# A decoder layer on eight cores: a two-level tree of programs, no blocks, one output behind the branches

**Trace summary.** One profiled execution on the slowest core, in us unless ns is written; L12 is line 12 of the kernel. 1 busy time (PEld: TensorE's weight loads), 2 busy tenths in 40 slices (PEclk: granted clock), 3 DMA queues, 4 the chain that ended last, 5 costly groups with the idle time before them and its releaser, 6 DMA issues.

```text
span 464.5 us, 5671 instructions; the slowest of 8 cores (425.3 to 464.5 us)
## 1 busy us (share of the span) xinstructions
PE 277.0 (60%) x1956; PEld 128.5 (28%) x1956; DVE 221.0 (48%) x635; ACT 107.0 (23%) x337; POOL 102.3 (22%) x135
## 2 busy tenths in 40 slices
PE   0166577679989968887513764445454555544454
PEld 0046466557744415533301110000010000000000
DVE  0026468773374504239889973333333333333333
ACT  0036978454463112022122110000000000000000
POOL 0127000017000000005640023333232333333230
PEclk9988678875597988999865995555555555555556
DMA  0838587358342999944999978988988899999954
GB/s 12 257 88 253 209 292 241 95 148 234 83 103 63 216 279 414 422 198 175 358 323 341 346 264 262 267 264 247 286 254 274 244 267 272 259 266 252 256 166 165
DMA packets 20852, 109.35 MB, mean 235 GB/s; under 512 B 2752, under 2 KB 4256, under 8 KB 10688
## 3 DMA queue, kind: packets, MB, share of 16 engines
q0 software_dynamic: 9504, 67.11, 46.7%
q1 hardware_dynamic: 10880, 41.45, 28.4%
q10 hardware_dynamic: 416, 0.18, 0.2%
HBM read 108.42 MB, written 0.26 MB: 234 GB/s over the span
## 4 chain that ended last, share of the span: by engine, by line
DMA 42%; issue 5%; POOL 4%; PE 3%; DVE 2%; another core or an unknown queue 0%; POOLq 0%; ACT 0%; DVEq 0%
DMA arena<-in_peer_uv_dram,arena 42%; POOL arena L1986 4%; PE ps L1822 1%; PE ps L1773 1%; POOL arena L1992 0%; DVE arena L1886 0%; PE ps L1783 0%; DVE arena L1885 0%; DVE arena L1879 0%; DVE arena L1964 0%; PE ps L1794 0%; PE ps L2108 0%; DVE arena L1887 0%; DVE arena L1889 0%
## 5 line engine op out<-in xcount | busy, mean ns | idle before, releaser
L1822 PE MATMUL ps<-arena 128*64 128x512 f32 x256 | 110.5, 956 | 116.2 <-DVE arena L1952 116.2
L1959 DVE CUSTOM_DVE_ANT_0 arena<-arena 128x1024 f32<-128x1024 f32 x64 | 78.4, 1226 | 116.5 <-DMA arena<-in_peer_uv_dram,arena 116.3
L1986 POOL DMA_INDIRECT arena<-in_peer_uv_dram,arena x62 | 74.8, 1207 | 251.5 <-DVE arena L1908 96.9
L1822 PEld LDWEIGHTS ps<-arena 128*64 128x64 f32 x256 | 19.7, 188 | 207.5 <-issue 207.5
L1865 ACT ACTIVATE arena<-arena 128x1 f32<-128x1 f32 x64 | 13.0, 203 | 198.2 <-DVE arena L1959 198.2
L557 PE MATMUL ps<-arena 128*128 128x65 f16 (+2 forms) x408 | 26.8, 237 | 13.6 <-DVE arena L1313 12.6
L557 PEld LDWEIGHTS ps<-arena 128*128 128x128 f16 (+1 forms) x408 | 24.7, 117 | 16.2 <-issue 10.2
L1313 DVE SCALAR_TENSOR_TENSOR arena<-arena 128x1024 f16<-128x1024 f32 (+1 forms) x18 | 20.4, 1135 | 12.6 <-ACT arena L1061 12.6
L1689 POOL TENSOR_TENSOR arena<-arena,consts 128x128 f32<-128x128 f32 x20 | 8.5, 452 | 60.3 <-PE ps L606 51.7
L1952 DVE TENSOR_SCALAR arena<-consts,arena 128x64 f32<-128x64 f32 x64 | 19.9, 311 | 0.0
L905 PE MATMUL ps<-arena 128*64 128x512 f32 x64 | 17.2, 659 | 3.9 <-DMA arena<-in_w_gate_dram 3.9
(11 more groups left out here) (332 smaller groups left out, 381.5 us busy)
## 6 DMA issues: line engine op xcount, KB each, us to landing
arena<-in_w_in_dram SPq DMA_DIRECT2D x18, 512.0 KB, 4.8
arena<-in_w_gate_dram SPq DMA_DIRECT2D x16, 512.0 KB, 5.6
arena<-in_w_q_dram SPq DMA_DIRECT2D x8, 1024.0 KB, 14.8
arena<-in_w_out_dram SPq DMA_DIRECT2D x8, 512.0 KB, 15.3
arena<-in_mla_w_o_dram SPq DMA_DIRECT2D x4, 512.0 KB, 5.7
arena<-in_rw_w_o_dram SPq DMA_DIRECT2D x4, 512.0 KB, 6.0
arena<-in_peer_uv_dram,arena POOLq DMA_INDIRECT x66, 7.4
arena<-in_w_ukv_dram SPq DMA_DIRECT2D x2, 512.0 KB, 3.9
```

Of the source, the lines that this page charges most:

```text
L1822: last = pe.matmul(ps[HALF[b], 5 + b], weights[:, j % 4], rows[s][:, D + b * T:D + (b + 1) * T], start=False, stop=j == PICKS - 1)
L1959: dve.tensor_tensor_reduce(junk, rows[s][:, 0:D], xrep, 1.0, 0.0, ALU.mult, ALU.add, dots[:, j:j + 1]).then_inc(dot_done, 1)
L1986: pool.indirect_dma_start(rows[s], None, io["peer_uv"], bass.IndirectOffsetOnAxis(ap=index[:, j:j + 1], axis=0)).then_inc(row_ld[s], 16)
```

**Starting point.**

| | us |
|---|---|
| median of 3 runs | 463.53 (462.76 to 464.07) |
| profiled execution | 466.37 |
| span of its slowest core, core 5 | 464.5 |

**Computes.**

```python
def reference(x, positions, ...):                    # x (1, 512, 1024) float32
    xn = rms_norm(h, norm1_w)
    p_rw, q_down, kv_down, k_pe_raw, g_a, g_b = jnp.split(xn @ w_in, offs, axis=-1)
    y_a = rwkv7_branch(p_rw, ...)                    # delta-rule scan over all earlier tokens, 8 heads of 64
    y_b = mla_branch(q_down, kv_down, k_pe_raw, ...) # causal attention, 8 heads
    mixed = jax.nn.sigmoid(g_a) * y_a + jax.nn.sigmoid(g_b) * y_b
    h = h + mixed @ w_out
    return h + peer_ffn(rms_norm(h, norm2_w), ...)

def peer_ffn(hn, ...):                               # per token: 8 heads x 16 experts of 16384
    ...                                              # two top-16 lists of 128 keys, top 16 of their 256 sums
    u = peer_u[idx]
    act = jax.nn.gelu(jnp.einsum("td,ted->te", x_blk, u), approximate=False)
    return jnp.einsum("te,ted->td", g * act, peer_v[idx])
```

**Patch.** The chain of nested branches becomes a tree of two levels. The blocks are gone: an engine's functions follow one another, and only semaphores order the engines (a wait on `cleared`, set when the trunk's semaphores are cleared, stands in the trunk's tail now). Some semaphores are merged. The output copies and stores leave the peer phase and stand once, behind the branches. With 256 tokens three gathers are in flight, not four. TensorE's first products wait on a merged semaphore. The diff, without the change of indentation:

```diff
+def runs_on(engine):
+
+    return lambda body: body(engine)
...
-    with nc.Block() as block:
...
-        @block.tensor
+    @runs_on(nc.tensor)
         def _(pe):
...
-            pe.wait_ge(warm_ready, 1)
+        pe.wait_ge(pad_ready, 1)
             for cols in (T, T, T // 2):
                 pe.matmul(ps[:, 0, 0:cols], warm[:, 0:P], warm[:, 0:cols], start=True, stop=True)
...
+        pe.wait_ge(k.cleared, 1)
             for side, bank_ in ((0, 3), (1, 6)):
...
                     if side == 1 and i == 1:
-                        pe.wait_ge(k.hw_ready, 1)
+                    pe.wait_ge(k.h_dve, k.H_DVE["hw0"])
                         k.turn_h(pe, 0).then_inc(k.hT_done, 1)
...
     rows = early + [k.view(kb, [2 * D]) for kb in (106, 122, 90, 162.25, 114, 146.25, 130, 186.25, 170.25)]
     NROWS = len(rows)
-    in_flight = {P: 2, 2 * P: 4}.get(k.window)
+    in_flight = {P: 2, 2 * P: 3}.get(k.window)
...
                     if l == 0 and i == 2:
-                        pe.wait_ge(k.hw_ready, 2)
+                    pe.wait_ge(k.h_dve, k.H_DVE["hw1"])
                         k.turn_h(pe, 1).then_inc(k.hT_done, 1)
...
-            pe.wait_ge(k.cleared, 1)
             queries(0)
...
-                    if b == 0 and j == PICKS - 1:
-                        last.then_inc(first_summed, 1)
+                if j == PICKS - 1:
+                    last.then_inc(k.summed, 1)
+            if j < PICKS - 1:
                 last.then_inc(row_used, 1)
...
-            act.wait_ge(first_summed, 1)
-            act.activation(y_out[HALF[0]], ps[HALF[0], 5], ACT.Copy).then_inc(y_ready[0], 1)
-            act.wait_ge(y_ready[0], 1)
-            act.dma_start(io["out"][:, 0:T], y_out[HALF[0]]).then_inc(k.stored, 16)
...
-            dve.wait_ge(row_used, PICKS)
-            dve.tensor_copy(y_out[HALF[1]], ps[HALF[1], 6]).then_inc(y_ready[1], 1)
...
+def output(nc, k, io):
+
+    y_out = k.view(36, [T])
+
+    @runs_on(nc.scalar)
+    def _(act):
+        act.wait_ge(k.summed, 1)
+        act.activation(y_out[HALF[0]], k.ps[HALF[0], 5], ACT.Copy).then_inc(k.y_ready[0], 1)
+        act.wait_ge(k.y_ready[0], 1)
+        act.dma_start(io["out"][:, 0:T], y_out[HALF[0]]).then_inc(k.stored, 16)
+
+    @runs_on(nc.vector)
+    def _(dve):
+        dve.wait_ge(k.summed, 2)
+        dve.tensor_copy(y_out[HALF[1]], k.ps[HALF[1], 6]).then_inc(k.y_ready[1], 1)
+
+    @runs_on(nc.sync)
+    def _(sp):
+        sp.wait_ge(k.y_ready[1], 1)
             sp.dma_start(io["out"][:, T:], y_out[HALF[1]]).then_inc(k.stored, 16)
             sp.wait_ge(k.stored, 32)
...
         free = nc.snapshot_sems()
         place = nc.values_load(io["place"], min_val=0, max_val=3)
+        with nc.If(place > 1):
         with nc.If(place == 3):
             program("four", 4 * P)
         nc.restore_sems(free)
         with nc.Else():
-            with nc.If(place == 2):
                 program("three", 3 * P)
             nc.restore_sems(free)
             with nc.Else():
-                with nc.If(place == 1):
-                    program("two", 2 * P)
+            with nc.If(place == 0):
+                program("one", P)
                 nc.restore_sems(free)
                 with nc.Else():
-                    program("one", P)
+                program("two", 2 * P)
+        output(nc, k, io)
```

More of the change, by code:

```diff
@@ new lines, in phase_trunk @@
+    S = lambda names: map(k.sem, names.split())
+    x_ld, w_ld, gate_ld, w_out_ld = ([k.sem(f"{name}{s}") for s in range(n)] for name, n in (
+        ("x_ld", KT // 2), ("w_ld", NRAW), ("gate_ld", KT), ("w_out_ld", KT // 2)))
+    w_first_ld, pos_ld = [k.sem(f"w_first_ld{n}") for n in range(2)], k.sem("pos_ld")
+    small_ld, vec_ld, lora_ld, ukv_ld, up_ld, mask_ld, w_b_ld, w_a_ld = S(
+        "small_ld vec_ld lora_ld ukv_ld up_ld mask_ld w_b_ld w_a_ld")
+    k.subk_ld, k.w_q_ld = k.sem("subk_ld"), [k.sem(f"w_q_ld{l}") for l in range(HL)]
@@ new lines, in _, with x_load, w_load, branch_load @@
+    @runs_on(nc.sync)
+    def _(sp):
+        def x_load(pair):
+            rows = io["xT"][2 * pair * P:2 * (pair + 1) * P, FIRST:].rearrange("(n p) t -> p n t", p=P)
+            sp.dma_start(x[:, 2 * pair:2 * pair + 2], rows).then_inc(x_ld[pair], 16)
+        def w_load(n):
+            sp.dma_start(ring[n % NRAW], io["w_in"][n]).then_inc(w_ld[n % NRAW], 16)
+        def branch_load(weights, name, j, loaded):
+            sp.dma_start(weights[j], io[name][j * P:(j + 1) * P, :]).then_inc(loaded, 16)
+        def load_beside(n):
+            if n in (5, 6):
+                branch_load(w_b, "mla_w_o", n - 5, w_b_ld)
+            if n in (7, 8, 9, 10):
+                if n == 10:
+                    sp.wait_ge(total_ready, 1)
+                branch_load(w_a, "rw_w_o", n - 7, w_a_ld)
+            if n in (11, 12):
+                if n == 11:
+                    sp.wait_ge(sq_ready, KT)
+                else:
+                    sp.wait_ge(rope_ready, 2)
+                branch_load(w_b, "mla_w_o", n - 9, w_b_ld)
+        x_load(0)
+        for half in range(2):
+            part_ = slice(half * KT // 2, (half + 1) * KT // 2)
+            sp.dma_start(ring[0][:, part_], io["w_in"][0][:, part_]).then_inc(w_first_ld[half], 16)
+            x_load(1 + half)
+        x_load(3)
+        w_load(1)
+        sp.dma_start(k.consts[:, :], io["consts"]).then_inc(small_ld, 16)
+        w_load(2)
+        for n, name in enumerate(streamed):
+            if n >= NRAW:
+                old = streamed[n - NRAW]
+                if old in PLAIN:
+                    sp.wait_ge(tile_done, T_AT[old] + 1)
+                else:
+                    sp.wait_ge(w_lo_ready, T_AT[old] - NPL + 1)
+            if n >= NPL:
+                w_load(n)
+            if light:
+                load_beside(n)
+            if n == NRAW - 1:
+                sp.dma_start(w2a2[0:64], io["rw_w2"]).then_inc(lora_ld, 16)
+                sp.dma_start(w2a2[64:128], io["rw_a2"]).then_inc(lora_ld, 16)
+                sp.dma_start(narrow_w["kpe"], io["w_kpe"]).then_inc(lora_ld, 16)
+                sp.dma_start(narrow_w["gd1"], io["w_gd_tail"]).then_inc(lora_ld, 16)
+                sp.dma_start(g2a, io["rw_g2"][0:P, :]).then_inc(lora_ld, 16)
+                sp.dma_start(g2b[0:32], io["rw_g2"][P:160, :]).then_inc(lora_ld, 16)
+        def gate_load(f, parts=(0, 1)):
+            for part_ in parts:
+                sp.dma_start(w_gate[f][HALF[part_]], io["w_gate"][f][HALF[part_]]).then_inc(gate_ld[f], 16)
+        def paced_gate_load(f, n):
+            for part_ in range(2):
+                sp.wait_ge(x_done, n + 2 * part_)
+                gate_load(f, (part_,))
+        def query_load(l):
+            for half in range(2):
+                sp.dma_start(k.w_q[l][half], io["w_q"][l, half]).then_inc(k.w_q_ld[l], 16)
+        def token_loads():
+            sp.dma_start(mask, io["mask"][:, FIRST:]).then_inc(mask_ld, 16)
+            for b in range(2):
+                sp.dma_start(k.norm2_rows[HALF[b]], io["norm2_rows"][b:b + 1].to_broadcast([C, T])).then_inc(mask_ld, 16)
+        def rest_of_early():
+            paced_gate_load(2, 7)
+            paced_gate_load(3, 11)
+            sp.wait_ge(x_done, 17)
+            token_loads()
+            sp.wait_ge(mla_pe, MLA_PE["qpe_up"])
+            sp.wait_ge(x_done, 5 * GR)
+            sp.wait_ge(sa_done, 1)
+            gate_load(4)
+            sp.wait_ge(s_done, 1)
+            gate_load(5)
+            sp.wait_ge(sa_done, 2)
+            gate_load(6)
+            if NCH > 2:
+                sp.wait_ge(s_done, 2)
+            else:
+                sp.wait_ge(s_scored, PAIRS - 1)
+            sp.wait_ge(v_done, TT)
+            gate_load(7)
+            sp.dma_start(k.x_own, io["x_own"]).then_inc(up_ld, 16)
+            for f in range(0, KT, 2):
+                sp.wait_ge(gate_done, (6, 7, 8, 10)[f // 2])
+                for f_ in (f, f + 1):
+                    sp.dma_start(w_out[f_], io["w_out"][f_ * P:(f_ + 1) * P, :]).then_inc(w_out_ld[f // 2], 16)
+            sp.wait_ge(gate_done, 14)
+            query_load(0)
+            sp.wait_ge(o_done, PAIRS)
+            sp.dma_start(k.subk, io["sub_keysT"]).then_inc(k.subk_ld, 16)
+            sp.wait_ge(s_scored, PAIRS)
+            sp.wait_ge(s_out, LAST)
+            sp.wait_ge(tail_pe, TAIL_PE["mla_out"])
+            query_load(1)
+            sp.wait_ge(s_done, LAST)
+            sp.wait_ge(r_done, LAST)
+            sp.wait_ge(tail_pe, TAIL_PE["rwkv_out1"])
+            query_load(2)
+            sp.wait_ge(r_out, LAST)
+            sp.wait_ge(sa_done, NCH)
+            query_load(3)
+        def rest_of_late():
+            paced_gate_load(2, 7)
+            paced_gate_load(3, 11)
+            sp.wait_ge(x_done, 17)
+            token_loads()
+            sp.wait_ge(mla_pe, MLA_PE["qpe_up"])
+            sp.wait_ge(x_done, 5 * GR)
+            sp.wait_ge(tt_out, NX + GR)
+            sp.wait_ge(k_done, PAIRS)
+            sp.wait_ge(v_done, TT)
```

(268 more changed lines are left out.)

2555 lines of the change are left out of this document (1113 added, 1442 removed).

**Outcome.** The kernel now needs 2.3% less time.

The kernel after takes 453.0 us (median of 4 runs, 452.15 to 453.2) where the kernel before took 463.8 in 4 runs beside it. The ratio is 0.9767, 95% interval 0.9737 to 0.9797: faster by 10.8 us. The forecast was 458.2 with a range of 455.0 to 461.5, so the direction held and the gain came out twice as large.

What follows compares the result with a forecast made beforehand. The slowest core, core 5, was taken as the bound: 464.5 - 5.4 (start) - 1 (between phases) + 0.5 (way out) = 458.6, with core 4 at 456.6. Half a microsecond was left to contention; forecast 458.2 us, range 455.0 to 461.5.

Steps and rivals of the forecast that it cites:

- the start of cores 1 and 5: Branches before the 128-token program: one taken branch in instead of three nested, read from SyncE's second load, 11.83 - 6.38 = 5.4 us off.
- the meeting between the phases: TensorE's 1.42 us standing before the first query product: about 1 us goes on every core.
- The way out of cores 0 and 4: After the last store: 3.9 us over the other programs, made while waiting with output behind the join; core 4 gains some 2.4.
- ScalarE's way: At the end: ScalarE has 3.34 us of waiting to hide the way out in, so about 1.5 us may show.
- Three gathers in flight: Gathers of cores 3 and 7: three instead of four, between 340 and 260 GB/s, some 16 us later, about 451.
- Which core sets the end: End of the kernel: core 5 last at 458.6 us, core 4 at 456.6, cores 3 and 7 off the end.

**Why the prediction had the direction and only half of the size.**

The main cause of the measured 10.8 us is that two parts each freed another pair of late cores, and the time falls far only when both are freed. Before, cores 1 and 5 (128 tokens) ended at medians of 461.2 and 460.0 us, cores 0 and 4 (512 tokens) at 458.6 and 458.5. The two-level tree alone took 7.6 and 7.2 us off cores 1 and 5 and only 1.2 and 1.6 off cores 0 and 4: 462.6 us in place of 465.0. All but the tree took 4.8 and 5.1 us off cores 0 and 4 but left cores 1 and 5 slowest at 457.9 and 456.0: 461.6 us. Either alone is worth 2 to 3.5 us, with intervals that reach from 1 to 5.4; together they gave 10.8 us, and 8.2 in a second comparison on another chip.

**The step that failed: two terms of the sum were too small.** The sum took 5.4 us off the start of cores 1 and 5 and, for the end and the meeting between the phases, 2.4 + 1 us off core 4. The start of core 5 gained 13.2 us, the end of core 4 some 5, its meeting 1.4. Both terms had to be larger for the time to fall as it did: with core 4 at the forecast 456.6 us, and the 1.3 us by which the time lies above the longest span now, it would have stayed near 458, whatever core 5 did. In the two profiled executions core 4 gained 11.4 us within its span: 3.7 at the end, 1.4 between the phases, and 6.3 in stretches for which the sum had no term (1.4 before the first product with w_out, 2.3 from the first query product to the first dot product, 2.6 in the gathers). The 6.3 us have no shown cause, and they may be scatter in good part: by the medians on the second chip core 4 gained 6.6 us in all and core 0 6.1.

**The start of cores 1 and 5: right in its cause, mis-sized because it was read from the wrong engine.** The prediction took 5.4 us for two taken branches fewer, from SyncE's second load (11.83 against 6.38 us). SyncE moved as forecast, to 5.85. But of the engines that the trunk needs SyncE was the first to arrive. On core 5 VectorE had begun at 20.8 us, and ScalarE had issued the load of `vecs`, for which VectorE then waited, only at 19.0 and computed from 26.4; after the change it was 5.7, 5.1 and 11.8, and the first product of the input projection moved from 41.1 to 27.9 us, 13.2 us. With the old nest put back into the new kernel VectorE began at 16.9 and ScalarE computed from 24.0 us again, and with the tree alone core 5 reached its first product with w_out at 173.6 us, as in the kernel after (173.8; 187.8 before). So the late start belongs to the branches. The Trainium skill ("Runtime: NRT & Kernel Launch", section "Instruction fetch mechanics") says that a taken branch to a target outside the window of fetched code has to wait for a fetch of its page. The traces agree: before and after, SyncE stands 2.8 to 5.2 us at its first load on every core whose program lies behind a taken branch, 0.46 on core 4, which takes none.

**The way out of cores 0 and 4: right place, size too small, reason only half right.** The prediction took 3.9 us for the way over the other programs and kept 2.4 of it as gain. Measured on core 4, the stretch from the last product to the end of the span fell from 7.7 to 4.0 us. Beyond that the time lies above the longest span by 1.3 us after, by 2.6 to 2.9 before where core 0 or 4 was last on the first chip: some 5 us in all. Two things make it up, and they work only together. With the tree alone, so with blocks, a core that has a way out (0, 4) ended 7.6 us after its last product, one that has none (3, 7) 3.8. With the output inside the programs but no blocks, all cores ended 3.5 to 3.7 us after it, and the time was 456.6 us, 4.0 above the longest span: against 1.3 with the output behind the join, its place is worth about 2.7 us. With the blocks put back and the output behind the join, core 4 needed 9.6 us from its last product to its end, and the kernel 459.1 us against 454.0 beside it: the blocks are worth 5.1 us. But as long as the blocks stand, the output behind the join gains nothing that can be seen: ratio 0.9933 with it, the merged semaphores and three gathers, 0.9939 with the tree alone. What the traces suggest is this: blocks make all engines meet and only then go the way out; without them an engine goes as soon as its own work is done, while the last products or the store still run. The prediction's guess that 1.5 us of ScalarE's way would show was too cautious: its copy began 0.5 us after core 4's last product.

**The meeting between the phases: about right.** 1 us was forecast. From the first product with w_out to the first query product, core 4 went from 10.6 to 9.2 us and core 5 from 9.4 to 7.7; with the blocks put back core 5 took 9.4 again, with 1.5 us of standing. Core 4 took 9.5 then, so on that core the runs don't show that the blocks made the difference.

**Three gathers in flight: wrong, though it cost nothing.** The prediction let cores 3 and 7 end some 16 us later. They didn't: core 3 moved 338 GB/s with three in flight and 337 with four, at a DMA share of 0.99, and ended at 426.0 us against 425.3. With four put back the time was 454.2 against 454.0. The step set the rate between that of two and that of four; but with two the DMA share is 0.86 to 0.91, and the third transfer fills that gap.

**What the sum left out: the neighbours.** It let cores 0 and 4 gain nothing from lighter traffic. With the tree alone, which changes nothing in their program but the branches at its head and end, they ended 1.2 and 1.6 us earlier; adding the tree to the kernel without blocks took 0.3 and 1.2 us more off them (with four gathers in flight with 256 tokens, on the same chip). From the first dot product of a gather to the end of the last product they took 142.3 and 141.3 us before and 139.3 and 138.7 after, but 142.6 and 142.2 with the tree alone, though core 5 was 13.9 us shorter there. The Trainium skill ("HBM Reference", section "Specifications (TRN2)") says that the two cores of a domain share its bandwidth and gives about 716 GB/s for both. The trace before fits such sharing: cores 4 and 5 moved 395 and 260 GB/s, cores 6 and 7 342 each, so 655 and 684 together. That an earlier core 5 hands bandwidth to core 4 is not shown: the tree alone speaks against it in the gathers, and single runs of a core scatter by as much.

**Which core sets the end.** The sum ended with core 5 at 458.6 and core 4 at 456.6. They came to 442.9 and 448.6, and the slowest was core 2 at 451.6, of which the sum did not speak; in the four runs of the kernel after the last core was 2, 6, 1 and 4. Of core 5's 21.6 us, some 6 lie in its gather stage, and no run says from where.

**What to carry to other kernels.**

When cores of different work end within a few microseconds of each other, forecast each group for itself and take the latest: a part that frees one group shows almost nothing until the other is freed too. A late start is read from the engine that the first real work waits for, not from the first engine to issue something. And where engines leave a branch, drop the block and put the last store behind the join, both at once: here the second gained nothing while the blocks stood, and 2.7 us without them.

**What the runs showed of the hardware that was not expected.**

- The way through branches differs much by engine on one core: in the kernel before, core 5's SyncE issued its first load at 6.53 us while VectorE started at 20.8 us. What the core is late by is set by the engine that its first real work waits for: 13.2 us at the first product of the input projection, where SyncE's second load moved by 6.0.
- The time can lie above the longest span of the profile by an amount that depends on the code: 1.3 to 1.4 us with the output behind the join, 1.6 to 1.7 with blocks put back, 4.0 to 4.1 with the output inside the branches and no blocks, mostly 1.8 to 2.9 in the kernel before. A span that shrinks is not yet a gain, and one that stays is not yet none.
- Three gathers of 128 rows of 8 KB in flight move as much as four, 338 against 337 GB/s; two move 257 to 269, while their neighbour cores load too.
